# Identity matmuls among the first transposes, and large matmul groups spread over more of the last pairs, in a hybrid attention and pooling layer on 8 cores

### Which function is being tuned?

```python
h = rmsnorm(x, pre_norm_g)
q, k, v, g_a, u_p, g_p = split(h @ w_in)        # 512, 128, 128, 512, 512, 512 columns
a = banded_attention(q, k, v, rel_bias, sink) * silu(g_a)   # 8 query heads of 64, 2 key heads, |i-j| <= 128
p = multiscale_pool(u_p, pool_w, pool_scale) * silu(g_p)    # 4 channel groups, windows 2, 4, 8, 16
mixed = concat(a, p) @ w_out
x = x + rmsnorm(mixed, post_norm_g)
```

### Which lines change?

Two edits.

First, entries ("warm", n, number) are put between the first transposes: n matmuls of 128x128 with the identity as both operands, written into `ob`, with no wait and no semaphore. Nobody reads what they write; the first real pv writes over it. There are 70 in all, 54 ahead of k 0 and 16 ahead of q (0,0). Only `pe_program` knows the entry.

Second, from step 36 on (the 37th, steps being counted from 0) the account grows by 1.4 and not by 1.6 per step, so the same groups, in nearly the same order, are spread over more steps. The line of the bank table is reworded since "warm" entries have three parts; it picks out the same entries as before.

```diff
     tile(0)
     tile(1)
-    put(("xt", 0))
+    put(("warm", 8, 0), ("xt", 0), ("warm", 8, 1))
     tile(2)
-    put(("xt", 1), ("xq", 3), ("xr", 3))
+    put(("xt", 1), ("warm", 8, 2), ("xq", 3), ("xr", 3))
     cast(1)
-    put(("xs", 3), ("xt", 2))
+    put(("xs", 3), ("xt", 2), ("warm", 10, 3))
     cast(1)
-    put(("xt", 3), ("xq", 4), ("xr", 4), ("k", 0), ("xs", 4), ("v", 0), ("xt", 4))
+    put(("xt", 3), ("warm", 20, 4), ("xq", 4), ("xr", 4), ("k", 0), ("xs", 4), ("v", 0), ("xt", 4), ("warm", 16, 5))
...
-        work += WORK
+        work += WORK if i < SLOW else WORK2
...
 WORK = 1.6
+SLOW = 36
+WORK2 = 1.4
...
+            elif kind == "warm":
+                for _ in range(tok[1]):
+                    pe.matmul(ob[:, 0:128], lhsT=ident[:], rhs=ident[:], start=True, stop=True)
```

More of the change, by code:

```diff
@@ L322 @@
 for tok_ in ORDER:
-    if tok_[0] == "oi" or tok_[0] in ("k", "v", "q", "u", "uh", "ga", "gp", "post", "oh", "xt", "ot", "pt") and ("oi",) + tok_[1:] not in PLACE:
+    if tok_[0] == "oi" or tok_[0] in ("k", "v", "q", "u", "uh", "ga", "gp", "post", "oh", "xt", "ot", "pt") and not (tok_[0] == "oh" and ("oi",) + tok_[1:] in PLACE):
         if tok_[0] == "oi":
```

### Where does the old version spend its time?

One profiled execution on the slowest core, in us unless ns is written; L12 is line 12 of the kernel. 1 busy time (PEld: TensorE's weight loads), 2 busy tenths in 40 slices (PEclk: granted clock), 3 DMA queues, 4 the chain that ended last, 5 costly groups with the idle time before them and its releaser, 6 DMA issues.

```text
span 311.0 us, 7391 instructions; the slowest of 8 cores (306.7 to 311.0 us)
## 1 busy us (share of the span) xinstructions
PE 265.2 (85%) x1970; PEld 137.7 (44%) x1970; DVE 183.5 (59%) x456; ACT 174.2 (56%) x447; POOL 147.9 (48%) x202
## 2 busy tenths in 40 slices
PE   0447899998868999799999989999999897959780
PEld 0225354554434444345675556545444342324330
DVE  0462055326947786777455758865758685573553
ACT  1423265776754658665676676766666573553320
POOL 1362128225762488855254588331378431550322
PEclk9999599999999999999999999999999999887687
DMA  5999999144473669799956259878272947271013
GB/s 158 330 296 329 245 306 291 56 131 141 139 209 132 172 160 191 199 178 288 224 104 171 61 140 275 228 122 187 53 188 51 213 106 133 82 158 67 0 67 135
DMA packets 55050, 52.22 MB, mean 168 GB/s; under 512 B 40506, under 2 KB 43068, under 8 KB 55012
## 3 DMA queue, kind: packets, MB, share of 16 engines
q1 hardware_dynamic: 54176, 51.65, 64.1%
q10 hardware_dynamic: 836, 0.12, 0.3%
HBM read 33.92 MB, written 8.40 MB: 136 GB/s over the span
## 4 chain that ended last, share of the span: by engine, by line
PE 76%; DVE 7%; issue 6%; POOL 4%; DMA 2%; ACT 2%; ACTq 0%; DVEq 0%; POOLq 0%
PE ring L671 34%; PE ring L751 18%; PE sS L695 6%; PE ob L718 5%; PE ring L650 3%; PE ring L659 3%; DMA sb_upT<-onehot 2%; PE ring L640 2%; PE ring L705 2%; DVE sb_os L947 2%; PE ring L726 1%; DVE sb_onorm L921 1%; ACT sb_Win_b L787 1%; POOL sb_rstd L978 1%; PE ring L736 1%
## 5 line engine op out<-in xcount | busy, mean ns | idle before, releaser
L671 PE MATMUL ring<-sb_hT,sb_Win_b 128*128 128x512 bf16 (+4 forms) x640 | 123.2, 342 | 8.4 <-ACT sb_Win_b L787 6.5
L898 DVE CUSTOM_DVE_ANT_0 sb_sc<-sS,sb_B 128x385 f32<-128x385 f32 x128 | 66.7, 555 | 60.5 <-PE sS L695 48.1
L828 ACT ACTIVATE sb_P<-sb_sc,sb_nm 128x385 bf16<-128x385 f32 x128 | 77.8, 609 | 43.0 <-DVE sb_nm L898 41.8
L671 PEld LDWEIGHTS ring<-sb_hT,sb_Win_b 128*128 128x128 bf16 x640 | 56.3, 99 | 57.6 <-issue 13.9
L751 PE MATMUL ring<-sb_Wout_b,sb_G 128*128 128x512 bf16 x256 | 65.1, 401 | 7.0 <-DVE sb_os L947 4.5
L1079 POOL TENSOR_TENSOR sb_os<-sb_os,sb_slots 128x1024 f32<-128x1024 f32 (+1 forms) x16 | 35.5, 2221 | 19.2 <-DVE sb_os L947 19.2
L751 PEld LDWEIGHTS ring<-sb_Wout_b,sb_G 128*128 128x128 bf16 x256 | 24.5, 102 | 34.8 <-issue 13.1
L834 ACT ACTIVATE sb_junk<-ring 128x512 bf16<-128x512 f32 x32 | 18.9, 592 | 29.7 <-PE ring L751 29.7
L1046 POOL TENSOR_TENSOR sb_ta<-sb_upT 128x527 f32<-128x527 f32 x16 | 17.5, 1092 | 26.8 <-DVE sb_yT L885 9.3
L982 POOL TENSOR_SCALAR sb_r<-sb_ms 128x1 f32<-128x1 f32 x16 | 4.8, 302 | 48.3 <-ACT sb_junk L834 47.7
L947 DVE SCALAR_TENSOR_TENSOR sb_os<-ring,sb_rstd,sb_gpost 128x512 f32<-128x512 f32 x32 | 22.5, 745 | 7.5 <-POOL sb_rstd L984 7.5
(11 more groups left out here) (84 smaller groups left out, 312.0 us busy)
## 6 DMA issues: line engine op xcount, KB each, us to landing
sb_slots<-x_ext SPq DMA_DIRECT2D x34, 512.0 KB, 5.0
y<-sb_os SPq DMA_DIRECT2D x14, 512.0 KB, 5.3
sb_slots<-w_in SPq DMA_DIRECT2D x8, 512.0 KB, 11.6
sb_slots<-w_out SPq DMA_DIRECT2D x8, 512.0 KB, 4.5
sb_Wout_b<-w_in SPq DMA_DIRECT2D x4, 512.0 KB, 14.6
sb_G<-w_in SPq DMA_DIRECT2D x4, 512.0 KB, 15.0
sb_B<-tab_scr SPq DMA_DIRECT2D x2, 768.0 KB, 19.2
sb_os<-w_in SPq DMA_DIRECT2D x2, 512.0 KB, 11.9
```

Of the source, the lines that this page charges most:

```text
L671: m = pe.matmul(bank(tok)[:, off:off + m_], lhsT=Win_b[:, dk, wcol:wcol + 128], rhs=hT[:, dk, col:col + m_], start=(dk == 0), stop=(dk == 7))
L828: act.activation(out=P[:, (n - 1) % 3, 31 + 385 * g:416 + 385 * g], in_=sc[:, g, :], func=AF.Exp, bias=nm[:, g:g + 1], scale=-1.0, accum_o ...
L898: dve.tensor_tensor_reduce(out=sc[:, g, :], in0=sS[:, g, 0:385], in1=B[:, 4 * g + c, ::-1], scale=-1.0, scalar=3e38, op0=ALU.add, op1=ALU. ...
```

### What were the times without the change?

| | |
|---|---|
| median of 3 runs | 314.3 us (313.61 to 314.85) |
| the profiled execution's own time | 312.23 us |
| span of its slowest core (core 0) | 311.0 us |
| spans of the other cores | 306.7 to 309.0 us |
| TensorE matmuls busy, core 0 | 265.2 us (85%) |
| VectorE, ScalarE, GpSimd busy | 59%, 56%, 48% |

### What was expected?

TensorE's own work bounds the middle, with losses at both ends. Core 6 becomes slowest: 309.0 - 8.0 (second edit) - 0.8 (first) = 300.2, taken as 301, 10 less than 311.0; beside the median of 314.3 that gives 304, range 299.5 to 310.

### Faster or slower?

Run time went down by 3.0%.

The changed kernel takes 304.56 us (median of 4 runs, 304.3 to 305.75) against 314.3, a ratio of 0.9699 with a 95% interval of 0.9666 to 0.9731. Forecast were 304.0 us in a range of 299.5 to 310. The profiled execution took 304.3 us. In some executions the cores of a die hold a lower clock and the time is longer; all medians, ratios and means here are taken over the others, which leaves out one execution each of both_again and filler_only, two of filler_16_only and three of before on chip B.

What follows compares the result with a forecast made beforehand.

Steps and rivals of the forecast that it cites:

- The sum: Whole kernel: slowest core 301 us, 302.2 for an execution like the profiled one, 304.3 beside the median; called 304, chance 0.48.
- Second edit 8.0: Spreading the groups over more steps: 9.4 us of waits recovered less 1.4 lost in step 62, bounds 3 and 10.7.
- Recovered waits, 9.4: Steps 52 to 62: of 12.1 us lost to waits and low clock, 2.7 stay and 9.4 are gained.
- the bank wait: Step 55: TensorE's wait of 1.99 us for a bank ahead of oh (11,1) goes away.
- "of" 12, 1.4: Step 62: this VectorE work now stands ahead of "on" 14, its 1.41 us fully on the path: loss 1.4.
- the clock rises during k 0, not ahead of it: Start: k 0 starts 0.9 us later, ends about as today; v 0 falls to about 2.0 on core 0.
- The rival that said so: Start: clock rises before k 0, which falls to 1.74 us undelayed on every core; 2.7 better, 301.5 us, chance 0.17.
- q to 3.61: Start: first two q groups fall to 3.61 us, 2.9 gained on core 0, TensorE being busy for part of the wait.
- No filler effect: Rival: the identity matmuls at the start do nothing, only the second edit works: 306.3 us, chance 0.12.
- VectorE as the pace of every one-group step: Rival, steps 37 to 60: 15 such steps each losing 0.84 us; slower, 317 us with the filler's 0.9; chance 0.07.
- only the three groups come back: Rival: second edit gives 3 us, new VectorE lags taking the rest, and the first 3: 308 us, chance 0.12.
- no effect: Rival: the moved groups change nothing, TensorE merely waits elsewhere: 314 us, chance 0.04.

Runs made afterwards that it cites:

- both_again: The changed kernel run again with nothing altered: 303.83 us, ratio 0.9663 to the unchanged kernel.
- filler_only: First edit alone: the changed kernel with its 70 identity matmuls but 1.6 groups per step kept to the end: 311.44 us, ratio 0.9898 to the unchanged kernel.
- filler_16_only: Changed kernel with only the 16 identity matmuls ahead of q (0,0), the 54 ahead of k 0 removed: 304.15 us, ratio 0.9726 to the unchanged kernel.
- before: The kernel without the change, run again on each chip: 314.47 us on chip A, 313.46 on chip B, 313.79 on chip C.
- of12_in_62_filled: fill_end with 28, 12, 48 identity matmuls at the start's later gaps, "of" 12 back in step 62, 28 matmuls for 8 ahead of pv (15,0): 301.92 us.
- of12_in_61: Changed kernel with "of" 12 put into step 61 in place of step 62: 304.00 us, ratio 0.9677 to the unchanged kernel.
- fill_end: of12_in_61 plus 24 identity matmuls in the waits of step 63, 8 ahead of pv (15,0), 16 ahead of oh (14,0): 300.70 us, ratio 0.9612.

### Why was the prediction right, and where it was not?

- **The sum.** 304.0 against 304.56, nearer than the steps were. The slowest core was summed as 301 us and had 303.2; and the 2.1 us between the profiled execution and the median, carried over from before, are 0.3 here (304.3 and 304.56). The two errors cancel, and that is luck. Second edit 8.0 against 6.9 alone; the first was summed as 4.0 on core 0 and 0.8 on core 6, and gave 3.0 alone and 3.75 on top of the second.
- **Recovered waits, 9.4.** Cores can be compared when their clock fell in the same places ahead of step 55. Those that fell once, at 84 us, took 238.0 us from the first qk to step 62 in before (cores 2, 3, 5, 7) and 229.3 or 229.4 in the changed kernel (0, 3, 4, 5, 6): 8.6. With the 1.9 lost behind step 62 that makes 6.7, which is the second edit's 6.9. The places that were named came out near their sizes: the bank wait is gone, steps 57 to 60 are 12.99 us long with 12.14 of work (12.0 and 0.7 forecast), the clock is 1.00 from step 55 to 61, "on" 10 and 11 cost 0.59 and 0.81 (0.5 to 0.8), "on" 13 0.85 (0.7). Where the remaining 0.8 of the 9.4 went no run divides.
- **"of" 12, 1.4.** The wait for "on" 14 is 1.82 us (1.9 forecast), but step 62 to the end grew by 1.9 us. That the loss goes "on the path in full" holds when the clock is held (of12_in_62_filled, 1.5). As the change stands, with the clock falling in the same waits, taking it back gives 0.9 us in the mean core and nothing that can be seen in the slowest (of12_in_61). The prediction asked for the clock only up to step 61; what it does behind is worth 1.8 us in the mean core and 2.6 in the longest span (fill_end against of12_in_61), more than "of" 12.
- **The step that failed: "the clock rises during k 0, not ahead of it".** It rose ahead of k 0 on six of eight cores. The rival that said so asked for k 0 at 1.74 on every core, and that failed too: on four of the six (cores 1, 2, 5, 7) the clock fell again in or behind the gap of 2.5 to 2.7 us ahead of tile 3, which was named against it, and k 0 takes what is left of the low stretch, 2.05 to 3.33 us; on core 4 it fell in the wait for weights, on core 6 it held. "q to 3.61" failed likewise: after the wait of 2.26 us behind the 16 matmuls it is 4.8 to 5.3 on six cores. It came true with 48 matmuls. v 0 near 2.0 held on seven cores. Earlier k 0 and slower q offset each other, and the first qk came to 45.6 to 46.7 on seven cores (45.5 to 46.5 forecast), so that it stands near the forecast for another reason.
- **A term put at nothing.** A sooner first qk was taken to be a sooner end. On core 0 it came 3.6 us sooner (49.39 to 45.79, 4.0 forecast), and the fall at 84 us that core 0 of before did not have took some 1.6 back.
- **The slowest core** was to be one with an unlucky clock. It is core 4, whose weights landed late, as again in both_again. That was not foreseen.
- **The rivals.** No filler effect is excluded by filler_only, whose interval ends at 0.9935. VectorE as the pace of every one-group step is excluded: from step 37 to 56 the largest wait for VectorE on core 4 is 0.81 us, and those above 0.4 stand only ahead of a block's first pv. That only the three groups come back is excluded by the 8.6 us for their 5.2, and no effect by the time.
- **Open:** how the 3.0 to 3.75 us divide between the 54 and the 16, beyond the hint that the 16 alone brought the first qk as far ahead; what decides whether a core falls at 84 and at 126 to 132 us, where all cores wait alike; why one core's weights land late.

### What carries over to other kernels?

Add up what each stretch takes against its work at the full clock, and move work that can stand anywhere into the stretch with the idle time: here 8.6 us came back ahead of step 62 by moving three groups of matmuls, 5.2 as their own time and the rest as waits and low clock. Before shaving a wait that stands ahead of a fall of the clock, hold the clock with a few matmuls in the waits that remain: here the fall was worth more than the wait (1.8 us against 0.9 in the mean core), and the shaving showed in full only with the clock held. A sooner start can meet a fall further on, so follow the gain through the whole span. With eight cores the time is the worst draw, so read all cores, and count what removes bad luck in the longest span as well as in the mean.

### What did the runs show of the hardware?

- The clock can fall in a wait of 1.82 us: on core 4 of the changed kernel, which had run at 1.00 and busy from step 61 on, it fell at 281.4 us, as that wait ended, and stayed at 0.50 to 288.2. With 24 matmuls put in the waits of step 63, and "of" 12 moved away, it fell there on no core. Waits of 2.40 us at 84 us and 2.26 at 130 brought it down on some cores and not on others.
- Transposes raise the clock as matmuls do: it first rose at 13.8 to 17.7 us on seven cores with them as filler, at 13.5 to 18.6 on six with matmuls (the changed kernel), at 25.1 to 27.8 on all eight of before.
- With all eight cores at work the granted clock of each stretch above that lies on one level is 0.50 or 1.00.
- Identity matmuls of 128 columns into a free bank delay nothing that can be seen while TensorE would wait anyway: with fill_end's 24 the stretch from step 62 to oh (14,0) takes 5.4 to 5.8 us, without them (of12_in_61) 5.4 to 6.2.
